# A layer's experts fetched once per group in the order of the groups' sizes, with the smallest group in a half-width fp32 slot

### What does this kernel compute?

```python
scores = jax.nn.sigmoid((t @ router_w).astype(jnp.float32))          # 16 experts
biased = scores + router_bias
grp = biased.reshape(T, N_GROUPS, EXPERTS_PER_GROUP)                  # 4 groups of 4
grp_score = jnp.sum(lax.top_k(grp, TOP_K)[0], -1)
sel_group = jnp.argmax(grp_score, -1)
...
_, top_idx = lax.top_k(jnp.where(in_group, biased, -jnp.inf), TOP_K)  # 2 experts in the group
...
h = jnp.einsum('td,edf->tef', t, w_gate_up)                           # 1024 -> 2 x 256
a = jax.nn.silu(h[..., :D_EXPERT]) * h[..., D_EXPERT:] * gates[..., None]
y = jnp.einsum('tef,efd->td', a, w_down)                              # 256 -> 1024
```

### What was edited?

Slots are now given by size. SP waits until DVE has sorted the groups by size (`order_ready`), and reads the number of each rank's group from memory (`ranked_group`). The largest group has slots 0 and 1, the next two slots 2 and 3, and the smallest the fifth slot of 64 rows. The steps go: four rounds of (slot 0, slot 1, small slot), one round per expert, then the four of slot 2 and the four of slot 3. Slots 0 and 1 use the same split blocks, so 16 experts x 3 = 48 blocks are loaded a layer, and 36 are split; those of the small slot stay raw and are multiplied in fp32 as they are, the 64 tokens standing on two column halves of the array (gate and up columns c x 128 go to half c; the two halves of the 1024 outputs of down to one half each). No expert block is loaded before `order_ready`.

The rest of the diff: the router's product gives tokens as rows at once, half by half as the transposes are copied; the selection is one comparison with a table of 640 places per token tile (`column`); the gathers for slots 0 and 1 come first, in eight products of 256 columns, then eight of 320; the gates are worked out after the first eight; the transposed hidden rows have one bank (`hT`) instead of two; `softmax_scores` is cut in two, and the maxima of MLA (`softmax_maxima`) stand behind the retention products and the copies of the sliding-window probabilities; the experts' first split is no longer in the attention.

```diff
+SMALL = N_SLOT - 1
+STEPS = ([(slot, rank, j) for j in range(PER_GRP) for slot, rank in ((0, 0), (1, 0), (SMALL, 3))]
+         + [(slot, rank, j) for slot, rank in ((2, 1), (3, 2)) for j in range(PER_GRP)])
...
+def new_blocks(n, kinds):
+    if not 0 <= n < N_UNIT:
+        return []
+    slot, rank, j = STEPS[n]
+    seen = any(STEPS[m][1:] == (rank, j) for m in range(n))
+    return [] if seen or rank == SMALL_RANK else [(kind, rank, j) for kind in kinds]
...
                     if b - N_RAW in BLOCKS:
-                        sp.wait_ge(*rested(b - N_RAW, l))
+                        sp.wait_ge(*(done_with if BLOCK_KIND[b - N_RAW][1] == SMALL_RANK else rested)(b - N_RAW, l))
...
-                first = [("A", 0), ("B", 0), ("A", 1), ("B", 1), ("D", 0), ("D", 1), ("A", 2), ("B", 2)]
-                for kind, n in first:
-                    load_block(kind, n, n // PER_GRP)
                 sp.wait_ge(x1_ready, (l + 1) * T)
...
+                sp.wait_ge(order_ready, l + 1)
                 for b in BLOCKS:
+                    rank = BLOCK_KIND[b][1]
+                    if rank not in group_of:
+                        group_of[rank] = sp.value_load(ranked_group[0:1, rank:rank + 1], min_val=0, max_val=N_GRP - 1)
+                    load_block(b)
...
                 for n in range(N_UNIT):
+                    for key in new_blocks(n + 1, "AB"):
+                        high_block(*key)
...
                     gate_of(n)
                     if n >= 1:
                         if n + 1 < N_UNIT:
-                            high_block("D", n - 1)
+                            for key in new_blocks(n - 1, "D"):
+                                high_block(*key)
                         hidden_high(n - 1)
...
+                            if slot == SMALL:
+                                for c in range(2):
+                                    ins = nc.tensor.matmul(bank(job)[c * HD:(c + 1) * HD, 0:2 * P], XSC[:, kk, :], rows[:, k, c],
+                                                           start=first, stop=end)
...
+                    if slot == SMALL:
+                        rows = raw[b % N_RAW].rearrange("p (c h n) -> p c h n", c=2, h=2)
                         for c in range(2):
+                            for half in range(2):
+                                ins = nc.tensor.matmul(bank("sc")[half * HD:(half + 1) * HD, :], small_hid[n % 2][:, c * HD:(c + 1) * HD],
+                                                       rows[:, c, half], start=first and c == 0, stop=end and c == 1)
...
-                softmax_scores("mla", l, link, mla_p1, mla_p0, tb("mask_mla"), DQ ** -0.5)
+                softmax_scores("mla", l, mla_p1, mla_p0, tb("mask_mla"))
                 for h in range(RET_H):
...
                 for h in (1, 3, 5):
                     evacuate(f"swa_pT{h}", swa_pT[:, h, :], l, w=3 * P)
+                softmax_maxima("mla", l, link, mla_p1, mla_p0, DQ ** -0.5)
```

More of the change, by code:

```diff
@@ L317, in build @@
         rope_r = Arena(WB).take(4, SEQ)
+        small_hid = [XT[:, 2 * s, 0:P] for s in range(2)]
+        column = WA[:, 4 * UNIT:4 * UNIT + N_SLOT * P]
         sig = [Arena(WB, 2 * UNIT + 512 * s).take(512) for s in range(2)]
@@ L921, in hidden_high @@
                 def hidden_high(n):
[L922 to L938 removed]
+                    act.wait_ge(*full("hT", l, n))
@@ new lines, in hidden_high, with slot_high @@
+                    if STEPS[n][0] == SMALL:
+                        nc.scalar.copy(small_hid[n % 2], bank("hT")[:, 0:P]).then_inc(*took("hT"))
+                    else:
+                        nc.scalar.copy(HTH[n % 2][:, :], bank("hT")[:, 0:2 * P]).then_inc(hid_high, 1)
+                def slot_high(slot):
+                    jobs, m = SLOT_JOBS[slot]
+                    for half, job in enumerate(jobs):
+                        act.wait_ge(*full(job, l, m))
+                        dst = YC[:, 0, :] if slot == SMALL else Y[slot][:, 0, half * 512:(half + 1) * 512]
+                        nc.scalar.copy(dst, bank(job)[:, :]).then_inc(y_high, 1)
@@ L1173, in transpose_rows @@
                             ins.then_inc(*made(name))
-            def transposes_read(prefix, l):
-                for n in range(4):
-                    pe.wait_ge(*read(f"{prefix}{n}", l))
             def tile_of(name, n, w=SEQ):
@@ L1471, in unit_up @@
+                        if part == 0 and last:
                             ins.then_inc(blk_used, 1)
@@ L1498, in unit_down, with scatter @@
+                    if not end and LAST_STEP[rank, j] == n:
                         ins.then_inc(blk_used, 1)
-                def scatter(n, slots):
+                def scatter(n, slots, first=False, last=False):
                     t, half = n // 2, n % 2
-                    pairs = [(SELT[:, g * SEQ + t * P:g * SEQ + (t + 1) * P], XS[g][:, hl * D + half * 512:hl * D + (half + 1) * 512])
-                             for g in slots for hl in range(2)]
-                    ins = product(bank(f"y{n}")[:, :], pairs, slots[0] == 0, slots[-1] == N_SLOT - 1)
-                    if slots[-1] == N_SLOT - 1:
+                    pairs = []
+                    for g in slots:
+                        to = SELT[:, g * SEQ + t * P:g * SEQ + (t + 1) * P]
+                        if g == SMALL:
+                            part = slice(half * HD, (half + 1) * HD)
+                            pairs += [(to[part, :], YC[part, x, :]) for x in range(2)]
+                        else:
+                            pairs += [(to, Y[g][:, x, half * 512:(half + 1) * 512]) for x in range(2)]
+                    ins = product(bank(f"y{n}")[:, :], pairs, first, last)
+                    if last:
@@ L1516, in _ @@
                     pe.wait_ge(*read(f"selT{n}", l))
-                for half in range(2):
-                    pe.wait_ge(*read(f"sy{half}", l, N_GRP - 1))
+                early, late = (0, 1, SMALL, 2), (3,)
+                for slot in early:
+                    jobs, m = SLOT_JOBS[slot]
+                    for job in jobs:
+                        pe.wait_ge(*read(job, l, m))
                 for n in range(2):
                     pe.wait_ge(*free(f"y{n}", l))
-                    scatter(n, range(N_GRP))
+                    scatter(n, early, first=True)
                 hidden_T(N_UNIT - 1)
@@ L1529, in _ @@
                     if n < 2:
-                        pe.wait_ge(*read(f"sy{n}", l, N_GRP))
-                    scatter(n, range(N_GRP, N_SLOT))
+                        pe.wait_ge(*read(f"sa{n}", l, 2))
+                    scatter(n, late, last=True)
             l = NL
@@ L1925, in _ @@
-                for k in range(KD):
-                    for half in range(2):
-                        gather_low(k, half)
+                for k in range(KD):
+                    dve.wait_ge(gathered, l * 2 * KD + KD + k + 1)
+                    v.tensor_tensor(XSB[:, :, 1, k, :], bank(f"gb{k}")[:, 0:2 * P].rearrange("p (g q) -> p g q", g=2),
+                                    XSB[:, :, 0, k, :].bitcast(F32), ALU.subtract).then_inc(*took(f"gb{k}"))
+                    if k == 5:
+                        low_block("A", 0, 0)
```

486 lines of the change are left out of this document (258 added, 228 removed).

### What does the profiler show before the change?

How to read it: one execution, slowest core, us unless ns; L and a number is a source line. 1 busy time by engine, 2 the same in 40 slices (tenths; PEclk the granted TensorE clock), 3 DMA queues, 4 the chain that set the end, 5 groups by cost and what they waited for, 6 DMA issues and landing times.

```text
span 1042.1 us, 14371 instructions
## 1 busy us (share of the span) xinstructions
PE 1011.9 (97%) x5876; PEld 851.8 (82%) x5876; DVE 668.2 (64%) x816; ACT 541.6 (52%) x693; POOL 92.0 (9%) x75
## 2 busy tenths in 40 slices
PE   8999999999999999998999999999999999999998
PEld 8997648888888889975588888887999758999997
DVE  2105548899999571065578999996748546545544
ACT  3254424777777433444147777774468534434431
POOL 0380000000000013650000000000003100000000
PEclk9999899999999999999999999999999999999999
DMA  9910921599999539029216999986042624554441
GB/s 274 288 41 4 400 82 42 169 410 373 371 367 396 142 100 254 1 53 366 78 42 248 401 371 367 367 343 223 21 163 80 228 96 162 183 211 170 173 146 43
DMA packets 93303, 214.89 MB, mean 206 GB/s; under 512 B 25248, under 2 KB 56112, under 8 KB 82880
## 3 DMA queue, kind: packets, MB, share of 16 engines
q1 hardware_dynamic: 91456, 209.40, 56.0%
q0 software_dynamic: 1504, 2.73, 1.2%
q10 hardware_dynamic: 288, 1.98, 0.5%
HBM read 213.05 MB, written 1.05 MB: 205 GB/s over the span
## 4 chain that ended last, share of the span: by engine, by line
PE 88%; DVE 6%; SPq 2%; issue 1%; ACT 1%; DMA 1%; DVEq 0%; ACTq 0%
PE bank L1117 78%; PE bank L1158 2%; DMA WE<-in_w_in 1%; PE bank L1210 1%; DVE X L1698 1%; DVE small L1690 1%; DVE X L1702 1%; PE bank L1479 1%; DVE X L1688 1%; PE bank L1192 1%; PE bank L1186 1%; PE bank L1171 1%; SPq L527 0%; SPq L524 0%; PE bank L1220 0%
## 5 line engine op out<-in xcount | busy, mean ns | idle before, releaser
L1842 DVE TENSOR_TENSOR BL<-WE,BH 128x2048 fp32r<-128x2048 f32 x120 | 273.6, 2290 | 24.8 <-ACT BH L801 22.5
L801 ACT CAST BH<-WE 128x2048 fp32r<-128x2048 f32 x120 | 228.9, 1909 | 43.4 <-PE bank L1117 43.3
L1117 PE MATMUL bank<-BH,XS_ALL 128*128 128x512 f32 x512 | 163.0, 390 | 0.0
L1117 PEld LDWEIGHTS bank<-BH,XS_ALL 128*128 128x128 f32 x512 | 96.2, 188 | 19.9
L1117 PE MATMUL bank<-BL,XS_ALL 128*128 128x512 f32 x256 | 99.6, 389 | 0.0
L651 POOL TENSOR_TENSOR QL<-WE,QH 128x2048 fp32r<-128x2048 f32 (+2 forms) x12 | 49.3, 4123 | 361.4 <-ACT QH L793 361.4
L1117 PE MATMUL bank<-WB,XT 128*128 128x512 f32 x160 | 70.4, 595 | 3.2 <-ACT XT L869 1.4
L1117 PE MATMUL bank<-XTH,WH 128*128 128x256 f32 x256 | 72.6, 284 | 0.8 <-DVE XTL L2005 0.8
L1117 PE MATMUL bank<-XTL,WH 128*128 128x256 f32 x256 | 72.4, 283 | 0.0
L1117 PE MATMUL bank<-XTH,WL 128*128 128x256 f32 x256 | 72.4, 283 | 0.0
L1117 PE MATMUL bank<-XTH,QH 128*128 128x256 f32 x224 | 64.7, 289 | 1.3 <-DVE QL L1776 1.3
(11 more groups left out here) (340 smaller groups left out, 2269.4 us busy)
## 6 DMA issues: line engine op xcount, KB each, us to landing
WE<-in_exp_w_gate_up SPq DMA_DIRECT2D x80, 1024.0 KB, 7.2
WE<-in_exp_w_down SPq DMA_DIRECT2D x40, 1024.0 KB, 7.1
WE<-in_w_up SPq DMA_DIRECT2D x16, 1024.0 KB, 5.4
WE<-in_w_down SPq DMA_DIRECT2D x16, 1024.0 KB, 6.3
WE<-in_w_in SPq DMA_DIRECT2D x7, 2048.0 KB, 8.4
WE<-in_w_in SPq DMA_DIRECT2D x8, 1024.0 KB, 8.3
WB<-in_w_out SPq DMA_DIRECT2D x2, 2560.0 KB, 9.8
WE<-in_w_in SPq DMA_DIRECT2D x12, 256.0 KB, 7.3
```

Source lines behind the costliest of these rows:

```text
L801: nc.scalar.copy(BH[b % N_PAIR][:, :], raw[b % N_RAW]).then_inc(blk_high[b % N_PAIR], 1)
L1117: ins = nc.tensor.matmul(dst, lhsT, rhs, start=first and n == 0, stop=last and n == len(pairs) - 1)
L1842: v.tensor_tensor(BL[b % N_PAIR][:, :], raw[b % N_RAW], BH[b % N_PAIR][:, :].bitcast(F32), ALU.subtract).then_inc(blk_low[b % N_PAIR], 1)
```

### How fast was the old version?

| | us |
|---|---|
| median of 3 runs | 1045.01 (1043.53 to 1045.77) |
| profiled execution, whole | 1044.29 |
| its span in the trace | 1042.1 |
| PE busy / PEld busy | 1011.9 / 851.8 |
| DVE busy / ACT busy | 668.2 / 541.6 |
| DMA | 214.89 MB, mean 206 GB/s |
| splits of expert blocks: ACT / DVE, 120 each | 228.9 / 273.6 |

### What happened to the run time?

The kernel now needs 1.8% less time.

The changed kernel takes 1025.85 us (median of 4 runs, 1024.7 to 1027.49) against 1045.03 for the one before on the same chip: a ratio of 0.9819, 95% interval 0.980 to 0.9838. Forecast was 1021.5, so the direction and the range held and the gain was smaller by 4.35 us than said. The profiled execution took 1025.02 us, its span is 1023.0 (1042.1 before).

What follows compares the result with a forecast made beforehand. PE's matmuls were taken to bound the kernel. Terms of -7.4 a layer, -14.8 for two, plus softmax -8.2 gave -23.0, from 1044.29 to 1021.3, stated as 1021.5 us; 8-in-10 range 1011 to 1035.

Steps and rivals of the forecast that it cites:

- Small slot: Expert stage: four small steps a layer at 5.3 us against 8.43, -12.5; changes between 64 and 128 columns +0.9.
- Softmax order: Attention: PE's idle before the fourth retention score and the half clock behind it go, -4.7 and -3.5, together -8.2.
- Two new waits: Expert stage: PE waits behind the first small step (+1.3) and in step 13's up product (+1.6), +2.9 a layer.
- Start of the experts: Gathers to first expert products: PE waits for the first blocks' splits, gathers get narrower, net +1.5 a layer.
- The clock: Idles of about 2 us before the ranks and the first expert lower PE's clock, +1.0 a layer.
- The router's own terms: Router stage: DVE's scoring starts earlier, -1.9 a layer; group order and selection between rank and selection, +0.7.
- Splits and loads at nothing: Expert stage: splits fall from 60 to 36 and loads from 60 to 48 a layer, costed at nothing.
- rival 2: Expert stage: splits don't keep up with small steps, cover 0.4 us; +2.8 a layer, 1027; chance 0.25 with rival 1.
- Rival 1: Clock halves at each new idle, four stretches a layer; +5.8 a layer, 1033; chance 0.25 together with rival 2.
- rival 3: Small steps: column halves don't overlap, a step takes 10.5 us, not 5.3; 1060; chance 0.06.
- Rival 4: Waits are smaller: first splits done within the gathers and the clock stays; -4 a layer, 1013; chance 0.14.

Runs made afterwards that it cites:

- the last kernel: Changed kernel with output banks exchanged, first down block split earlier, small slot's scatter together, two small steps at the group change, router idles filled, fillers resized: 1011.25 us.

### Why was the prediction right in direction and 4.35 us short?

1. **Small slot, -12.5 + 0.9 a layer: right.** A round fell from 25.29 to 22.40, four make -11.5 to -11.6. Up was said 3.46 and is 3.45, down 1.73 and is 1.87. Changing between 64 and 128 was said 0.09; on this the Trainium skill (TensorEngine Tiling (Array Packing), Tiling Modes, Key Properties) speaks of a drain of the engine, and the trace again shows 0.09 of it, at the scatter. Where a small down stands alone between wide products its two changes cost 0.44 together.
2. **Softmax order, -8.2: right**, -8.38 between the traces, 8.2 given back when undone, and the split into wait and clock holds.
3. **Two new waits, +2.9: right.** 1.10 and 1.66 of idle for 1.3 and 1.6; with what a wait costs behind it 3.2.
4. **Start of the experts, +1.5: a little less.** +0.44, and 0.48 in the first two up products. DVE's subtraction ended the wait, as said, not a load.
5. **The step that failed: the experts' stage counted to the last down product only.** The sum had no term for the scatter, though the change turns eight of its forty matmuls into 64-row ones. That is +1.74 a layer, 3.5 in the run, and the kernel with the scatter together took all of it back.
6. **The clock, +1.0 a layer: the size right by luck, the place wrong.** I put it ahead of the ranks and of the first expert, behind idles of about 2 us. It fell in the router stage behind idles of 0.23 and 0.56, and cost 1.1 in each layer there; ahead of the ranks no idle was left, and behind the 1.17 ahead of the first expert it stayed full. In the other profiles the named places do occur, seldom: behind that 1.17 it fell in 4 of 24 layers, at about 1 us each. The router's own terms were better than said: where the half clock was short the ranks come 2.1 earlier (said 1.9), and from there to the gathers it takes 0.1 more (said 0.7).
7. **Missing: the banks.** Behind layer 0 +1.89. The bank map stood in the diff; I read it for the experts and not for who takes the banks next.
8. **Splits and loads at nothing: right for the change, for too simple a reason.** "PE was busy all through" says that less work on DVE gives nothing; it does not say that DVE has room. The 0.4 us of cover that rival 2 named is 0.6, and 2.29 more in a round costs PE.

From the forecast's 1021.3 the profiled 1025.02 is 3.7 away: +3.5 for the scatter, +1.9 behind the banks, +0.6 for the two waits, +1.2 in the rest of the expert stage; against them -1.2 at the start of the experts, -1.4 in the router stage with its clock, -0.8 for the softmax and the start of the run. Of the 1.2, 0.5 is the last small down of each layer, which stands alone behind step 13: from start to start the two transposes ahead of it take 0.31 us for 0.14, it takes 1.87 where 1.73 was said, and the wide up behind it 5.58 for 5.45, 0.44 where two changes were said to cost 0.18. The remaining 0.7 is not traced to a line.

Rival 1 (clock at each new idle) came true at few of the idles that it meant, rival 2 stayed behind its 0.6 us of cover, rival 3 is refuted. Rival 4's time, 1013, is what the last kernel reaches, by edits and not by itself.

### What carries over to other kernels?

Follow a change of shape to the last reader of what it makes: the small slot was costed where it is multiplied and not where it is scattered, and the banks where they are filled and not where they are next taken. Idle time of a helper engine is no cover unless it lies ahead of the moment at which PE comes for the result. And a filler must be sized for the wait that it fills, since at half clock it becomes the wait.

### What was not expected of the hardware?

- 64-row matmuls on the two row halves, into different PSUM banks, run side by side as well: four in 0.67 us, where two in one half had taken 0.66.
- Halves need not alternate strictly: with two in a row on one half the pace is the same, with runs of eight 32 matmuls take 4.65 us for 3.62.
- The granted clock fell behind idles of 0.23 and 0.56 us among the router's 16-column products in 22 of 22 layers, and did not fall in three of eleven cases behind 2.15 us. Filled idles kept it: 0.999 of full on the mean over the last kernel. What else decides it stays open here.
- A wait for a split cost PE about 0.27 to 0.29 us beyond its idle: 0.16 of it is the overlap of PE's rows that the wait ends, 0.11 the slower first product behind it.
